# Raw rows to the router, an fp32 gather for expert 0, and two side jobs done at expert 12

### What is the reference?

```python
x = x + mixed @ w_out                                # 256 x 1024, float32
h = rmsnorm(x, g_ffn)
logits = h @ w_router + b_router                     # 32 experts
top_val, top_idx = lax.top_k(logits, 4)
gate = softmax(top_val)
# for each expert e, over the rows routed to it:
gu = xs @ w_up[e] + b_up[e]                          # w_up[e]: 1024 x 2048
g, up = minimum(gu[:, :1024], 7), clip(gu[:, 1024:], -7, 7)
act = (up + 1) * g * sigmoid(1.702 * g)
ys = act @ w_down[e] + b_down[e]                     # w_down[e]: 1024 x 1024
x = x + segment_sum((ys + b_down) * gate)
x = x + sigmoid(rmsnorm(x) @ w_ple_gate) * rmsnorm(p @ w_ple_proj, g_ple_post)
```

### What was edited?

The rows go to the transposes as they are after the output projection; the router's weights are multiplied with the gain, and the logits with the reciprocal root afterwards. The last output block is split into two of 256 columns, and the steps of the router for the second 128 rows are put between them. Expert 0 is gathered by fp32 matmuls straight from `XN`, the first 128 rows ahead; the bf16 parts are made after that gather. `XN` lies in another part of the arena, so place 8 is loaded after the last logits alone. The embeddings and the down biases move to expert 12 (`ASIDE`), beside its matmuls. The core of the diff:

```diff
-    jobs += ["out0", "out1", "out2", "xt0", "xt1", "pt", "out3", "lg", "pp0", "xt2", "xt3", "pp1", "pp2",
-             "rk", "pp3"]
+    jobs += ["out0", "out1", "out2", "xt0", "xt1", "out3", "xt2", "lg0", "rk0", "out4", "xt3", "xt4", "lg1", "rk1"]
...
-        XN = area(A_Q, TB, D)
+        XN = area(A_V + 1536, TB, D)
+        JUNK = area(A_V + 512, D)
...
-        PIN = area(A_V + 3584, TB, PLE)
+        SELF = area(A_V + 3840, TB, CAP)
...
+        ASIDE = FIRST + 3 * PERIOD
...
-                    wait_full(sp, "lg")
-                    sp.wait_ge(S["cast_set"], 3 * TB)
+                    wait_full(sp, "lg1")
...
+            pool.wait_ge(M["gx_full"], 1)
             for i in range(2):
                 pool.wait_ge(S["cast_set"], 2 * i + 2)
                 pool.tensor_tensor(XN[:, 0, :], XN[:, 0, :], XB[:, i, 0, :], ALU.subtract).then_inc(S["rest_set_0"], 1)
...
+            act.dma_start(GROUT.rearrange("p (c k) -> p c k", k=2),
+                          g_ffn[0].rearrange("(c p k) -> p c k", p=P, k=2)).then_inc(S["router_in"], 16)
+            act.dma_start(WR.rearrange("p (c k) n -> p c k n", k=2),
+                          w_router[0].rearrange("(c p k) n -> p c k n", p=P, k=2)).then_inc(S["router_in"], 16)
+            act.dma_start(BROUT, b_router[0:1, :].broadcast_to([P, E])).then_inc(S["router_in"], 16)
...
-                for c in range(2):
-                    released(act, f"out{2 * t + c}")
-                act.activation(XN[:, t, :], X2[:, t, :], ACT.Square, accum_out=SSQ[:, 2 + t:3 + t]).then_inc(S["x2_sq"], 1)
...
-                if t == 0:
-                    wait_full(act, "pt")
-                    release(act.activation(PT_IN, pairs(ps("pt")[:, :], PLE // P), ACT.Copy), "pt")
-            def embeddings(c):
+                act.wait_ge(S["x2_normal"], t + 1)
+                act.activation(XN[:, t, :].rearrange("p (c k m) -> p c k m", c=2, k=4),
+                               X2[:, t, :].rearrange("p (c m k) -> p c k m", c=2, k=4),
+                               ACT.Copy, scale=RSTD[:, 2 + t:3 + t]).then_inc(S["xn_set"], 1)
...
+            released(act, "out0")
+            squared(0, "out1", slice(0, D), 2)
+            normal(0)
+            squared(1, "out2", slice(0, 512), 3)
+            squared(1, "out3", slice(512, 768), 6)
+            squared(1, "out4", slice(768, D), 7)
+            normal(1)
...
+            cast(0)
+            act.wait_ge(S["top_set"], 1)
             for t in range(TB):
                 act.activation(GATES[:, t, :], LOGIT[:, t, 0:E], ACT.Exp, bias=NTOP[:, t:t + 1]).then_inc(S["exp_set"], 1)
-            embeddings(1)
-            act.wait_ge(S["pp_ms"], 1)
-            act.activation(PRT, PSQ[:, 0:TB], ACT.Sqrt).then_inc(S["pp_root"], 1)
+            cast(1)
+            cast(2)
...
-            act.activation(TABLE, PSQ[:, 0:1], ACT.Sigmoid)
-            act.wait_ge(S["gt_full"], 1)
-            act.activation(GT, bank[ATB][:, 0:SEQ].rearrange("p (t n) -> p t n", t=TB),
-                           ACT.Copy).then_inc(S["gt_set"], 1)
-            with act.Fori(0, E) as e:
+            act.activation(TABLE, SSQ[:, 0:1], ACT.Sigmoid)
+            with act.Fori(0, ASIDE) as e:
+                expert(M, e)
+            embeddings()
+            expert(M, ASIDE)
...
+            def choose(t):
+                wait_full(dve, f"lg{t}")
+                release(dve.scalar_tensor_tensor(LOGIT[:, t, 0:E], ps(f"lg{t}")[:, 0:E], RSTD[:, 2 + t:3 + t], BROUT,
+                                                 ALU.mult, ALU.add), f"lg{t}")
+                released(dve, f"lg{t}")
+                st.link(dve.max(TOP8[:, 8 * t:8 * t + 8], LOGIT[:, t, 0:E]))
+                st.link(dve.memset(TOP8[:, 8 * t + 4:8 * t + 8], NEVER))
+                st.link(dve.match_replace(LEFT[:, t, :], TOP8[:, 8 * t:8 * t + 8], LOGIT[:, t, :], TAKEN))
+                dve.tensor_tensor(CHOSEN[:, t, :], LEFT[:, t, 0:E], LOGIT[:, t, 0:E],
+                                  ALU.not_equal).then_inc(S["chosen_set"], 1)
+            def ranked(t):
+                wait_full(dve, f"rk{t}")
+                dve.wait_ge(S["chosen_set"], t + 1)
+                release(dve.scalar_tensor_tensor(RANK[:, t, 0:E], ps(f"rk{t}")[:, 0:E], 1.0, CHOSEN[:, t, :],
+                                                 ALU.add, ALU.mult), f"rk{t}")
+                released(dve, f"rk{t}")
+                return dve.tensor_scalar(SELF[:, t, :], SLOT[:, 0:CAP], RANK[:, t, 0:1], None, ALU.is_equal)
...
+            dve.wait_ge(S["router_in"], 16 * 3)
+            dve.tensor_tensor(WR, WR, spread(GROUT, E), ALU.mult).then_inc(S["router_set"], 1)
...
+            choose(0)
+            turned("xt2", 1, 0, 4)
+            turned("xt3", 1, 4, 2)
+            ranked(0).then_inc(S["sel_first_set"], 1)
...
+            choose(1)
+            ranked(1).then_inc(M["sel_set"], 1)
...
+            dve.wait_ge(S["gx_half"], 1)
+            dve.tensor_tensor(XS[:, 0:4, :], pairs(bank[GX][:, 0:4 * CAP], 4), spread(GFFN[:, 0:4], CAP),
+                              ALU.mult).then_inc(S["xs_half"], 1)
...
+            def turn(job, t, k0, n):
+                b = take(job)
+                rows = X2[:, t, :].rearrange("p (c m k) -> p c k m", c=DT // 2, k=2)
...
+            def gather_first(t, ds):
+                for d in ds:
+                    at = CAP * (d % 4)
+                    last = pe.matmul(bank[GX if d < 4 else YB][:, at:at + CAP], XN[:, t, P * d:P * (d + 1)], SELF[:, t, :],
+                                     start=(t == 0 and d % 4 == 0), stop=(t == 1), skip_group_check=True)
+                return last
...
+            turn("xt0", 0, 0, 4)
+            turn("xt1", 0, 4, 4)
+            output_half(0, range(DT))
+            pe.wait_ge(S["router_set"], 1)
+            released(pe, "xt0")
+            released(pe, "xt1")
+            logits(0, range(DT))
+            released(pe, "out2")
+            turn("xt2", 1, 0, 4)
+            output_half(1, range(4))
+            released(pe, "out3")
+            turn("xt3", 1, 4, 2)
...
+            done(pe.matmul(take("rk0")[:, 0:E], TRI, CHOSEN[:, 0, :], start=True, stop=True), "rk0")
+            released(pe, "xt2")
+            logits(1, range(4))
+            output_half(1, (6, 7))
...
+            gather_first(0, range(5))
+            pe.wait_ge(S["chosen_set"], 2)
+            done(pe.matmul(b_rk[:, 0:E], TRI, CHOSEN[:, 1, :], start=False, stop=True), "rk1")
+            gather_first(0, range(5, DT))
+            pe.wait_ge(M["sel_set"], 1)
+            pe.wait_ge(S["xn_set"], 2)
+            gather_first(1, range(4)).then_inc(S["gx_half"], 1)
+            gather_first(1, range(4, DT)).then_inc(M["gx_full"], 1)
+            up_bias(M, 0, (1,))
...
+                        own = slice(E * q, E * (q + 1))
+                        pe.matmul(bank[SCATTER[q]][:, :], GT[own, t, :], BDOWN[own, :], start=True, stop=False)
+                    pe.matmul(bank[SCATTER[q]][:, :], WSELT[rows, t, :], Y[rows, :], start=not bias_too,
...
+            def embeddings(c):
+                if c == 0:
+                    pe.wait_ge(M["sc_add"], 4 * ASIDE)
+                    pe.wait_ge(S["ple_in"], 32)
...
+                elif c < 3:
+                    pe.wait_ge(S["pt_set"], 1)
+                    for t in range(TB):
+                        for k in range(PLE // P):
+                            last = pe.matmul(bank[EMBED[TB * (c - 1) + t]][:, :], PT_IN[:, k, P * t:P * (t + 1)],
+                                             WPP[:, k, 512 * (c - 1):512 * c], start=(k == 0), stop=(k == PLE // P - 1))
+                        last.then_inc(S["pp_full"], 1)
...
+                    now = aside and j == FIRST
+                    up(M, n, here, beside=embeddings if now else None)
                     gather(M, n + 1)
-                    down(M, n, here)
```

More of the change, by code:

```diff
@@ L215, in hybrid_layer @@
         BROUT = small[:, 186:218]
+        GROUT = small[:, 250:250 + DT]
         AKC = small[:, 218:234]
@@ L993, in _ @@
[L993 to L1009, removed]
+            pick(M, 0)
+            def add_output(job, t, cols):
+                wait_full(dve, job)
+                part = X2[:, t, cols]
+                release(dve.tensor_tensor(part, part, ps(job)[:, 0:cols.stop - cols.start], ALU.add), job)
@@ new lines, in _ @@
+            dve.wait_ge(M["gx_full"], 1)
+            dve.tensor_tensor(XS[:, 4:, :], pairs(bank[YB][:, 0:4 * CAP], 4), spread(GFFN[:, 4:], CAP),
+                              ALU.mult).then_inc(M["xs_set"], 1)
+            for t in range(TB):
+                last = dve.tensor_scalar(NTOP[:, t:t + 1], TOP8[:, 8 * t:8 * t + 1], -1.0, None, ALU.mult)
+            last.then_inc(S["top_set"], 1)
+            dve.wait_ge(S["cnt_full"], 1)
+            st.link(dve.tensor_reduce(CNT[0:1, 0:1], bank[7][0:1, 2 * E:3 * E], AX, ALU.max))
@@ L1055, in expert @@
                 activate(m, n)
-                if isinstance(n, int) and n == 0:
-                    add_biases()
```

(190 more changed lines are left out.)

165 lines of the change are left out of this document (85 added, 80 removed).

### Where does the old version spend its time?

One profiled execution on the slowest core, in us unless ns is written; L12 is line 12 of the kernel. 1 busy time (PEld: TensorE's weight loads), 2 busy tenths in 40 slices (PEclk: granted clock), 3 DMA queues, 4 the chain that ended last, 5 costly groups with the idle time before them and its releaser, 6 DMA issues.

```text
span 1190.0 us, 15790 instructions
## 1 busy us (share of the span) xinstructions
PE 1119.7 (94%) x6595; PEld 499.7 (42%) x6595; DVE 378.0 (32%) x835; ACT 142.6 (12%) x233; POOL 117.5 (10%) x150
## 2 busy tenths in 40 slices
PE   8999999999999999999999998999998998999988
PEld 4588887533333333333333333333333333333334
DVE  6547842442232222222222222222222221322232
ACT  2262011430000000000000000000000000000011
POOL 2995650100000000000000000000000000000000
PEclk9999999999999999999999999999999999999999
DMA  9922358599999999999999999999999999999970
GB/s 316 347 98 86 127 168 340 186 362 380 419 435 426 437 426 435 428 435 428 435 427 435 428 434 430 430 434 433 426 433 435 425 438 426 427 435 435 423 317 36
DMA packets 37151, 441.00 MB, mean 371 GB/s; under 512 B 8326, under 2 KB 9154, under 8 KB 21378
## 3 DMA queue, kind: packets, MB, share of 16 engines
q1 hardware_dynamic: 34896, 436.75, 87.6%
q0 software_dynamic: 752, 2.36, 0.6%
q10 hardware_dynamic: 1474, 1.47, 0.4%
HBM read 439.52 MB, written 1.05 MB: 370 GB/s over the span
## 4 chain that ended last, share of the span: by engine, by line
PE 67%; DMA 26%; DVE 5%; ACT 1%; issue 1%; SPq 0%; DVEq 0%
PE bank L1446 25%; DMA ring<-in_w_up_dram 17%; PE bank L1471 14%; DMA ring<-in_w_down_dram 9%; PE bank L1183 7%; PE bank L1483 4%; PE bank L1198 3%; PE bank L1575 2%; PE bank L1343 2%; PE bank L1354 2%; PE bank L1435 2%; PE bank L1460 1%; DVE arena L1024 1%; DVE arena L1028 1%; DVE arena L1022 1%; ACT arena L692 1%
## 5 line engine op out<-in xcount | busy, mean ns | idle before, releaser
L1446 PE MATMUL bank<-ring,arena 128*64 128x512 f32 x2048 | 452.3, 598 | 15.4 <-DMA ring<-in_w_up_dram 14.6
L1446 PEld LDWEIGHTS bank<-ring,arena 128*64 128x64 f32 x2048 | 144.0, 138 | 319.0 <-issue 293.5
L1471 PE MATMUL bank<-ring,arena 128*64 128x512 f32 x1024 | 230.2, 602 | 18.6 <-ACT arena L692 13.3
L1039 DVE TENSOR_TENSOR arena<-arena,bank 128x512 f32<-128x512 f32 x128 | 79.4, 681 | 297.5 <-PE bank L1483 297.4
L1471 PEld LDWEIGHTS bank<-ring,arena 128*64 128x64 f32 x1024 | 74.6, 138 | 153.7 <-issue 134.6
L1020 DVE TENSOR_SCALAR arena<-bank 128x512 f32<-128x512 f32 x32 | 22.1, 691 | 350.3 <-PE bank L1446 350.3
L1183 PE MATMUL bank<-arena,ring 128*128 128x256 f32 x384 | 86.4, 382 | 0.0
L690 ACT ACTIVATE arena<-arena 128x512 f32<-128x512 f32 x32 | 20.2, 630 | 519.0 <-DVE arena L1020 519.0
L1183 PEld LDWEIGHTS bank<-arena,ring 128*128 128x128 f32 x384 | 71.8, 190 | 12.7 <-issue 3.5
L1483 PE MATMUL bank<-arena 64*128 64x512 f32 x256 | 63.6, 615 | 0.8 <-ACT arena L694 0.8
L1423 PEld LDWEIGHTS bank<-arena 128*128 128x128 bf16 x1584 | 48.0, 98 | 26.7 <-issue 26.7
(11 more groups left out here) (236 smaller groups left out, 692.0 us busy)
## 6 DMA issues: line engine op xcount, KB each, us to landing
ring<-in_w_up_dram SPq DMA_DIRECT2D x47, 4096.0 KB, 33.1
ring<-in_w_down_dram SPq DMA_DIRECT2D x28, 4096.0 KB, 34.8
ring<-in_w_up_dram SPq DMA_DIRECT2D x34, 2048.0 KB, 27.6
ring<-in_w_down_dram SPq DMA_DIRECT2D x8, 2048.0 KB, 11.4
ring<-in_w_in_dram SPq DMA_DIRECT2D x7, 2048.0 KB, 16.2
ring<-in_w_glu_dram SPq DMA_DIRECT2D x2, 2048.0 KB, 8.4
ring<-in_w_out_dram SPq DMA_DIRECT2D x2, 2048.0 KB, 7.6
ring<-in_w_ple_gate_dram SPq DMA_DIRECT2D x2, 2048.0 KB, 35.6
```

The lines of the kernel that those rows point to most:

```text
L1039: dve.tensor_tensor(part, part, bank[SCATTER[q]][:, :], ALU.add).then_inc(m["sc_add"], 1)
L1446: last = pe.matmul(bank[UG + w][HALF * h:HALF * (h + 1), :].rearrange("p (m j) -> p m j", j=4), XS[:, k, :], columns[:, h, :, :], start=Fa ...
L1471: last = pe.matmul(bank[YB][HALF * c:HALF * (c + 1), :], ACTT[:, j, HALF * h:HALF * (h + 1)], piece[:, j, 512 * c:512 * (c + 1)], start=(h ...
```

### How fast was the old version?

| what | value |
|---|---|
| time, median of 3 | 1192.54 us (1191.34 to 1193.31) |
| profiled execution, its own time | 1191.77 us |
| its span | 1190.0 us |
| TensorE (PE) busy | 1119.7 us, 94% |
| VectorE / ScalarE / GpSimd busy | 378.0 / 142.6 / 117.5 us |
| DMA | 441.00 MB, mean 371 GB/s |
| chain that ended last | PE 67%, DMA 26%, VectorE 5%, ScalarE 1% |
| logits of 128 rows (16 records) | 1.97 us, twice |
| embeddings, each of the four groups on PE | 1.88 to 1.98 us |
| all 8 transposes of 128 rows | 1.04 and 1.06 us |
| load of place 8 waits for the last bf16 cast | 13.4 us, once |

### Did it help?

Change in run time: -0.27%.

| | before | changed |
|---|---|---|
| time, median of 20 executions | 1192.76 us | 1190.29 us |
| all executions | 1191.22 to 1194.38 us | 1185.81 to 1192.82 us |
| ratio of the times, 95% interval | | 0.9973 (0.9963 to 0.9983) |

The kernel is 0.27% faster. Its 20 times lie in two groups with nothing between them: 7 from 1185.81 to 1187.07 us (mean 1186.6) with a mean granted clock of 0.993 or 0.994, and 13 from 1190.07 to 1192.82 us (mean 1191.0) with 0.989 to 0.991. The 20 times of before are one group. The profiled execution of the changed kernel took 1186.99 us, so its trace shows the shorter group.

The account below looks back on a forecast made before the run. The prediction took the weight stream at 432 GB/s as the bound: 1192.5 us less 4.7 for expert 0's earlier start and 2.3 for closed gaps gives 1185.5 us, 8 times in 10 between 1181 and 1189.5.

Parts of the forecast that it names:

- The stream sets the end, and its idle time ahead of expert 0 is the prize: Weight stream at 432 GB/s bounds the end; only its idle time before saturating (74 GB/s at 230 to 240 us) is winnable.
- a gain of 7.0 us: Whole kernel: 4.7 us from expert 0's earlier start and 2.3 us of closed stream gaps, from 1192.5 to 1185.5 us.
- Expert 0 begins near 236.5 us: Router chain on PE from 216.7 us: the summed steps and VectorE waits let expert 0 start 4.7 us earlier.
- Expert 0 loses some 3 us of side jobs: Expert 0 sheds 1.98 us embeddings and some 2 us around biases; later places come free another 3 us earlier.
- 2.3 us of closed gaps in the stream: Weight stream after expert 0: later places freed earlier close small gaps, counted as 2.3 us off the time.
- The side jobs, some 10 us, cost nothing at expert 12: Expert 12: some 10 us of side jobs on PE fall where PE is ahead of the stream, costing nothing.
- The rival, a chain with too many crossings between engines: PE/VectorE/ScalarE crossings start expert 0 at 243 us, expert 12's waits stop the stream: 1196 us; slower at all 0.05.

### Why was the prediction wrong in its size, and where its mechanism held?

The main cause of the measured outcome: the shortened chain ahead of expert 0 brought its 4.6 us, and in 13 of 20 executions, by their mean clock, a fall of TensorE's granted clock from 1.00 to 0.50 (2.4 to 1.2 GHz) took most of the gain back before the weight stream could use it. These 13 took 1191.0 us in the mean, the seven others 1186.6. The forecast was 1185.5 us (1181 to 1189.5); the measured median is 1190.29 us, 0.27% faster than before where 0.6% was forecast.

- **The stream sets the end, and its idle time ahead of expert 0 is the prize.** Held, with the clock at 1.00. Between 230 and 240 us the stream went from 74 to 406 GB/s; the load of place 8, which had waited 13.4 us for the last cast, waited 2.2 us for the last logits. By 280 us the stream was 3.13 MB ahead of before, 7.2 us at 432 GB/s, where a gain of 7.0 us was forecast. But bytes ahead are not yet time: that execution ended 4.8 us earlier (1186.99 against 1191.77 us). So it is in part luck that the executions with that clock come within 1.1 us of the forecast: by 600 us the stream was 3.6 MB or 8.4 us ahead, more than forecast, and a stop that the forecast had put at nothing (the side jobs, below) took 1.7 MB of it back.
- **Expert 0 begins near 236.5 us.** With the clock at 1.00 it began at 236.61 us. This is the step that failed: it took every matmul of the new chain at the price of full clock. The fall was traced in two variants that run the same instructions up to expert 12 (the side jobs moved on to expert 21, and the eight matmuls at the end of expert 12 in another order), and not in the changed kernel itself. There the clock drops to 0.50 for some 10 us from about 233 us (worked out from the means of 5 us windows, 0.83, 0.50 and 0.65), and the first piece of expert 0 ends at 244.85 and 244.78 us, against 244.84 before the change. The steps that the fall slowed (the gather's last part, the biases, expert 0's first piece) took 4.8 us more in one of them, and by 280 us the stream was 1.20 and 1.15 MB ahead in place of 3.13. The two groups of times of the changed kernel are 4.4 us apart.
- **What the engine did before the clock fell.** It was busy: in the 5 us in which the fall came it idled 0.15 us. From 223 to 233 us it ran the last pieces of the output projection of 256 columns (4.0 us) and between them logits of 32 columns, transposes, bias matmuls of 32 rows and the new fp32 gather of 64 columns. The kernel before had three groups of embedding matmuls of 512 columns between its steps there (1.88 to 1.96 us each), and its clock was 1.00. With four 512-column matmuls put between, no execution of 11 had the mean clock of the 13 long ones, 0.989 to 0.991 (1190.04 us, 3.8 us of PE time dearer); with eight of 32 columns, which add 2.0 us, all 11 had it (1192.87 us). The Trainium skill, "TensorE: Matmul & The Clock Gate", section "HAM oscillation — how this bites in real kernels", has the clock fall when PE waits for DMA. That is seen in the kernel before in its waits for weights (0.91 from 720 to 740 us, after a wait of 2.31 us), but the fall here came with PE at work, and the measurement decides.
- **Expert 0 loses some 3 us of side jobs.** Held: from expert 0's start to expert 1's it took 30.9 us before and 28.0 after. The 2.3 us of closed gaps in the stream that the sum took from it are shown by no run alone.
- **The side jobs, some 10 us, cost nothing at expert 12.** This term was wrong too: PE was held 19 us longer (46.6 us for the expert against 27.6). The embeddings took 7.4 us of this, within the forecast, but biases of 32 rows by turns with scatter matmuls of 64 rows took 12.35 us in place of 3.1, partly at a clock of 0.50, and the stream stopped: 3.6 MB ahead by 600 us, it was 1.9 MB ahead by 640. The Trainium skill, "TensorEngine Tiling (Array Packing)", section "Key Properties", says that a change of tiling mode drains TensorE; the trace agrees that turns are dear, with 1.05 us a matmul by turns and 3.0 us for all eight when grouped. It does not show that the drain is the cost: 1.05 us is little more than the 0.93 us of one full matmul of 128 rows and 512 columns (3.70 us for four), while four biases in a group took 1.14 us together, so what the turns lose can as well be that the small matmuls no longer run side by side. No run tells the two apart. With the four biases first and the four scatter matmuls behind them the stop was gone, but the three executions of that kernel without the early fall took 1186.3 us in the mean against 1186.6, so the stop did not decide the median. At expert 6 the same jobs made the kernel 1197.49 us, at expert 21 1191.23 us (1189.9 in the mean where the clock speaks for no early fall): a hold-up of 18 to 19 us is not free wherever it stands.
- **The rival, a chain with too many crossings between engines, so that expert 0 starts at 243 us and waits at expert 12 stop the stream.** Its first half did not come true: PE waited 0.15 us or less in the chain. The stream did stop at expert 12, but PE was busy there (45.3 of 46.6 us) and held by the turns and the lower clock.

What stays open: why the clock falls in some executions and not in others of the same program, and why the kernel with the biases grouped is not faster than the shorter group. The one trace of it has the early fall; the stream is 1.42 MB, or 3.3 us, ahead of before at 1040 us, yet that execution ended 1.0 us earlier. PE waited 2.30 us for the second half of expert 29's up weights, until 1076.17 us (1077.08 before the change), and then ran that half in 8.78 in place of 7.09 us, at a mean clock of 0.83 from 1070 to 1080 us.

### What carries over to other kernels?

When a chain of small steps on TensorE is packed tighter and the wide work is taken out of it, look at the granted clock of that stretch in several executions, as two groups of times for one program can be one clock fall that comes or stays away. Work moved off a stage is free only if the buffer between that stage and the next can take the whole hold-up at that point: ask how full the ring is there, and whether enough steps follow to win the time back. Do matmuls of one row count together rather than by turns: four biases and four scatter matmuls took 3.0 us grouped and 12.35 us by turns, though here that alone brought no time.

### What was not expected of the hardware?

The granted clock halved with PE busy, at about 233 us, in the traces of two variants, and, by their mean clock, in 13 of 20 executions of the changed kernel and in all 11 with eight more short matmuls. The alternation of 32-row and 64-row matmuls cost about 1.05 us each at full clock, against 0.28 us for a bias and 0.50 us for a scatter matmul in groups (1.14 and 1.99 us for four), and the clock fell in it, or stayed low through it, in the traces with the turns at experts 6, 12 and 21.
